# Routing tile by tile, first lists by products, biases in four row groups: a hybrid encoder layer with 32 experts

## The edit

- **Output stage.** The `w_out` products go token tile by token tile instead of column half by column half: first k = 0 to 3 for all four tiles, then k = 4 to 7 of tile 0, 1, 2, 3. Residual, norm, transposes, router and choice of a tile are placed between them.
- **First lists.** The lists of experts 0 and 1 are computed by comparing each token's rank with the slot number and a product with the token numbers; their gathers do not use the table. The table is scattered after them.
- **Biases.** The three bf16 parts of a bias, which were on 96 partitions and chosen by a selection matrix, are stored to DRAM early; each step loads 4 x 3 rows to partitions 0, 32, 64 and 96 and adds them by four matmuls over 3 partitions each. Their splitting stands before the output stage's merges, on 128 partitions of 512 instead of 96 of 2048 elements.
- **Dense bias of down.** It is split in high and low parts (one matmul over 96 rows) and placed between the first expert's products.
- **Weight loads.** Chunks after the ring's first six wait only for their buffers, not for the table and the first gather.

```diff
         def sp_moe(sp):
...
             for n in range(MRAW):
                 ahead(n)
-            sp.wait_ge(h2_ready, NT)
-            sp.dma_start(h2_d.rearrange("(t p) d -> p t d", p=P), h2[:]).then_inc(h2_stored, 16)
+            for t in range(NT):
+                sp.wait_ge(h2_ready, t + 1)
+                sp.dma_start(h2_d[t * P:(t + 1) * P, :], h2[t % 2][:]).then_inc(h2_stored[t % 2], 16)
+            sp.wait_ge(chunk_used, NCH)
+            sp.wait_ge(b_stored, 16)
+            sp_brow(0)
             for n in range(MRAW, MRAW + AHEAD):
...
-
-            sp.wait_ge(listed, 16 * NT * TOPK)
-            sp.dma_start(lists[:, 1:BLOCKS + 1, :], table_d.rearrange("(p b) f -> p b f", p=P)).then_inc(lists_in, 16)
-            G = rounds_of(sp)
-            sp.wait_ge(xe_in, 16)
             for n in range(MRAW + AHEAD, HEAD + CPM):
                 sp.wait_ge(m_hi_done, n - MRAW + 1)
                 sp.wait_ge(m_lo_done, n - MRAW + 1)
                 ahead(n)
+            G = rounds_of(sp)
+            sp.wait_ge(m_used, 1)
+            sp_brow(2)
             sp_matrix(sp, wu_rows, D, 1, CPM)
...
             with sp.Fori(2, G) as g:
                 now = sp.snap((g % E) * D)
                 before = sp.snap(((g - 1) % E) * D)
+                sp.wait_ge(m_used, chunk_no(g - 1, 0) + 1)
+                sp_brow(sp.snap((g % E) * 2))
                 sp_matrix(sp, wg_rows, now, g, 0)
...
+            def sp_brow(e2):
+                for r in range(4):
+                    sp.dma_start(brow[32 * r:32 * r + 3, :], bias_d[bass.ds(e2 + 64 * (r // 2) + r % 2, 1), :, :].rearrange(
+                        "a i c -> (a i) c")).then_inc(brow_in, 16)
...
         def act_moe(act, link):
...
-            for c in range(HEAD):
-                if c == MSPL:
-                    take_x(0)
-                    act.wait_ge(lists_in, 16)
-                split(0, c)
+            squares(0)
+            squares(1)
+            take_h2T(0)
...
+            take_x(0)
+            for c in range(2, HEAD):
...
                 split(0, c)
             sigmoid(0)
             take_x(1)
+            G = rounds_of(act)
+            act.wait_ge(lists_in, 16)
             with act.Fori(1, G) as g:
...
         def dve_moe(dve, link):
...
+            for t in range(NT - 1):
+                resid(t)
+                mean(t)
+                norm_rows(t)
+            choose(0)
+            resid(NT - 1)
+            mean(NT - 1)
+            norm_rows(NT - 1)
+            for t in range(1, NT):
+                choose(t)
+
+            dve.wait_ge(ranked, 1)
+            rank = ps[:, RANK_BANK, 0:NT * E].rearrange("p (t e) -> p t e", t=NT)
+            link(nc.vector.scalar_tensor_tensor(rank1[:], rank, 1.0, chosen[:], ALU.add, ALU.mult))
+            for e in range(2):
+                nc.vector.tensor_tensor(rmat[e][:], slot1[:].unsqueeze(1).to_broadcast([P, NT, P]),
+                                        rank1[:, :, e:e + 1].to_broadcast([P, NT, P]), ALU.is_equal).then_inc(built, 1)
...
+            for e in range(2):
+                dve.wait_ge(first_made, e + 1)
+                nc.vector.tensor_copy(gfast[:, e:e + 1], ps[:, LIST_BANK[e], 0:1]).then_inc(first_ready, 1)
...
+            split(0, 0)
+            take_x(0)
+            split(0, 1)
+            count_rounds()
+            dense_weights()
+            bias_low()
+            split(0, 2)
+            split(0, 3)
+            split(0, 4)
+            dense_low()
+            split(0, 5)
+            add_bias(0)
+            add_bias(1)
+            split(0, 6)
+            split(0, 7)
+            add_bias(2)
+            add_bias(3)
             take_gate(0)
...
         def pool_moe(pool):
...
+            gather_first(0)
+            pool.wait_ge(r_consts, 11)
+            pool.wait_ge(table_set, 16)
+            pool.wait_ge(x_turned, 1)
+            gather_first(1)
+            pool.wait_ge(rows_listed, 1)
+            for i in range(NT * TOPK):
+                pool.indirect_dma_start(out=table_d, out_offset=bass.IndirectOffsetOnAxis(ap=rowidx[:, i:i + 1].bitcast(U32), axis=0),
+                                        in_=rec[:, i, :], in_offset=None).then_inc(listed, 16)
+
+            pool.wait_ge(listed, 16 * NT * TOPK)
+            pool.dma_start(lists[:, 1:BLOCKS + 1, :], table_d.rearrange("(p b) f -> p b f", p=P)).then_inc(lists_in, 16)
...
         def pe_moe(pe):
...
+            pe_out_front(pe)
+            pe_out_tile(pe, 0)
+            pe_out_tile(pe, 1)
+            turn_h2(0)
+            pe_out_tile(pe, 2)
+            turn_h2(1)
+            route(0)
+            pe_out_tile(pe, 3)
+            turn_h2(2)
+            route(1)
+            route(2)
+            turn_h2(3)
+            pe.wait_ge(r_consts, 11)
+            for t in range(NT - 1):
+                rank_tile(t)
+            route(3)
+            rank_tile(NT - 1).then_inc(ranked, 1)
...
+            for e in range(2):
+                pe.wait_ge(built, e + 1)
+                for t in range(NT):
+                    mm = nc.tensor.matmul(ps[:, LIST_BANK[e], 0:2], rmat[e][:, t, :], tokid[:, t, :], start=t == 0,
+                                          stop=t == NT - 1)
+                mm.then_inc(first_made, 1)
...
+            def gate_up(g, between=None):
                 pe.wait_ge(x_lo, g + 1)
-                pe.wait_ge(sel_ready, g + 1)
+                pe.wait_ge(brow_in, 64 * (g + 1))
                 if not (isinstance(g, int) and g == 0):
                     pe.wait_ge(gate_taken, g)
-                product(g, 0, xT_hi, xT_lo, 0, 0)
-                if not (isinstance(g, int) and g == 0):
                     pe.wait_ge(up_taken, g)
-                product(g, CPM, xT_hi, xT_lo, 2, 1)
+                for r in range(4):
+                    nc.tensor.matmul(ps[:, r, :], oneb[32 * r:32 * r + 3, :], brow[32 * r:32 * r + 3, :], start=True, stop=False)
+                product(g, 0, xT_hi, xT_lo, 0, True, between)
+                product(g, CPM, xT_hi, xT_lo, 2, True, between)
```

More of the change, by code:

```diff
@@ L123, in hybrid_encoder_layer @@
             chunks.append((j, k0, per))
+    PCH = GROUPS[NPG]["chunks"][0]
+    WCH = len(chunks)
+    for k0 in (0, 4):
+        for j in (NPG + 4, NPG + 5):
+            GROUPS[j]["chunks"].append(len(chunks))
+            chunks.append((j, k0, 4))
     NCH = len(chunks)
-    PCH = GROUPS[NPG]["chunks"][0]
     w2 = {
@@ L260, in hybrid_encoder_layer @@
[L260 to L267, removed]
+    wohi = [at(f"wohi{i}", kb, [P, CH], F32R) for i, kb in enumerate((119, 127))]
+    wolo = [at(f"wolo{i}", kb, [P, CH], F32R) for i, kb in enumerate((135, 143))]
@@ new lines, in hybrid_encoder_layer @@
+    bsrc = at("bsrc", 71, [P, 512])
+    bpart = at("bpart", 73, [P, 3, 512], BF16)
+    padrec = at("padrec", 87, [P, BLOCKS, 4], I32)
+    h2 = [at(f"h2_{i}", 151 + 4 * i, [P, D]) for i in range(2)]
+    h2T = [at(f"h2T{i}", 159 + 4 * i, [P, KD, P]) for i in range(2)]
+    sq_row = at("sq_row", 167, [P, D])
+    gffn = at("gffn", 171, [P, D])
+    wr = at("wr", 111, [P, KD, E])
+    br = at("br", 112, [P, E])
+    logits = at("logits", 112.125, [P, NT, E])
+    top8 = at("top8", 112.625, [P, NT, 8])
@@ new lines, in hybrid_encoder_layer @@
+    idx8 = at("idx8", 112.75, [P, NT, 8], U32)
+    idxf = at("idxf", 112.875, [P, NT, 8])
+    wexp = at("wexp", 113, [P, NT, 8])
+    iota_e = at("iota_e", 113.125, [P, E])
+    pick = at("pick", 113.25, [P, NT, TOPK, E])
+    chosen = at("chosen", 115.25, [P, NT, E])
+    chosen_b = at("chosen_b", 115.75, [P, NT, E], BF16)
+    wdense = at("wdense", 116, [P, NT, E])
+    rowsel = at("rowsel", 116.5, [P, NT * TOPK])
+    rowidx = at("rowidx", 116.5625, [P, NT * TOPK], I32)
+    mcount = at("mcount", 116.625, [P, NT * TOPK])
@@ new lines, in hybrid_encoder_layer @@
+    over_k = at("over_k", 116.6875, [P, NT * TOPK])
+    rec = at("rec", 116.75, [P, NT * TOPK, 4], I32)
+    rank1 = at("rank1", 117, [P, NT, E])
+    wd3 = at("wd3", 117.5, [P, NT, 3, E])
+    ptmp = at("ptmp", 87, [P, NT, TOPK, E])
+    rmat = [at(f"rmat{i}", 89 + 2 * i, [P, NT, P]) for i in range(2)]
+    bd = at("bd", 95, [96, D], F32R)
+    wdT3 = at("wdT3", 99, [96, SEQ], F32R)
+    bdraw = at("bdraw", 103, [96, D])
+    gfast = at("gfast", 5.875, [P, 2], I32)
+    upper = at("upper", 6, [P, P], BF16)
@@ L1023, in pe_output @@
             pe.wait_ge(normed, HEADS)
-            for j in OJ:
-                k = GROUPS[j]["kind"]
+            for j in OJ[:4]:
                 if j == NPG + 1:
@@ L1028, in pe_output, with out_bank, pe_out_step, pe_out_front @@
                 pe_group(pe, j, oset_free)
+        def out_bank(t, n):
+            return 4 * ((OJ[4] + t // 2) % 2) + 2 * (t % 2) + n
+        RANK_BANK, COUNT_BANK = out_bank(0, 1), out_bank(1, 1)
+        LIST_BANK = [b for b in (4, 5, 0, 1, 2, 3) if b not in (RANK_BANK, COUNT_BANK)][:2]
+        def pe_out_step(pe, c, kk, t, n):
+            k = chunks[c][1] + kk
```

(130 more changed lines are left out.)

341 lines of the change are left out of this document (160 added, 181 removed).

## The computation

```python
h = rms_norm(x, g_mix); z = h @ w_in
merged = sigmoid(gA) * (diff_attention(z) @ w_o_diff) + sigmoid(gB) * (mla_attention(z) @ w_o_mla)
x = x + merged @ w_out                       # (512, 1024) @ (1024, 1024)
# moe_ffn on hf = rms_norm(x, g_ffn), 32 experts, top 4 of them for each token
top_val, top_idx = top_k(hf @ w_router + b_router, 4); top_w = softmax(top_val)
# for each expert e, over the rows xb of hf that chose it:
gate = minimum(xb @ w_gate[e] + b_gate[e], 7); up = clip(xb @ w_up[e] + b_up[e], -7, 7)
y = ((up + 1) * gate * sigmoid(1.702 * gate)) @ w_down[e] + b_down[e]
out = rms_norm(x + sum over the 4 experts of top_w * y, g_final)
```

## The kernel as it stood

| | us |
|---|---|
| median of 3 runs (2049.39 to 2053.23) | 2051.04 |
| the profiled execution | 2049.88 |
| its span | 2047.9 |
| TensorE busy in the span | 1882.9 (92%) |
| VectorE busy | 1453.6 (71%) |
| ScalarE busy | 1196.0 (58%) |
| GpSimd busy | 301.9 (15%) |
| mean granted clock of TensorE | 0.956 |

### One profiled run, no edit

One profiled execution on the slowest core, in us unless ns is written; L12 is line 12 of the kernel. 1 busy time (PEld: TensorE's weight loads), 2 busy tenths in 40 slices (PEclk: granted clock), 3 DMA queues, 4 the chain that ended last, 5 costly groups with the idle time before them and its releaser, 6 DMA issues.

```text
span 2047.9 us, 25247 instructions
## 1 busy us (share of the span) xinstructions
PE 1882.9 (92%) x8819; PEld 1538.8 (75%) x8819; DVE 1453.6 (71%) x1098; ACT 1196.0 (58%) x1052; POOL 301.9 (15%) x286
## 2 busy tenths in 40 slices
PE   6999998978788997389999999999999999999993
PEld 5888886756677875177888888888888888888883
DVE  4322313358788345658999999999999999999992
ACT  4222423368755212247777777777777677777772
POOL 0000000022342001403221111111111111111111
PEclk9999998988889999589999999999999999999997
DMA  5443334521122335259999999999999999999993
GB/s 189 133 154 109 124 103 131 186 100 60 61 66 85 138 125 188 74 223 393 398 386 395 387 384 381 381 373 383 370 390 373 378 377 376 384 371 381 371 352 113
DMA packets 183617, 529.67 MB, mean 259 GB/s; under 512 B 21459, under 2 KB 45174, under 8 KB 183574
## 3 DMA queue, kind: packets, MB, share of 16 engines
q1 hardware_dynamic: 168854, 485.26, 63.0%
q0 software_dynamic: 14720, 43.83, 7.7%
HBM read 495.71 MB, written 42.24 MB: 263 GB/s over the span
## 4 chain that ended last, share of the span: by engine, by line
PE 82%; DVE 5%; ACT 4%; issue 4%; DMA 2%; POOL 2%; SPq 0%; POOLq 0%; ACTq 0%; DVEq 0%
PE ps L1673 33%; PE ps L1676 17%; PE ps L445 4%; PE ps L447 4%; PE ps L446 4%; PE ps L452 4%; PE ps L454 4%; PE ps L453 4%; PE ps L1645 1%; PE ps L1660 1%; PE ps L1653 1%; POOL table_scratch L1523 1%; ACT probs L762 1%; DMA raw<-in_w_down 1%; DVE soft L854 1%
## 5 line engine op out<-in xcount | busy, mean ns | idle before, releaser
L1411 DVE TENSOR_TENSOR wlo<-raw,whi 128x2048 fp32r<-128x2048 f32 x128 | 293.1, 2291 | 41.8 <-ACT whi L1280 41.6
L404 DVE TENSOR_TENSOR wlo<-raw,whi 128x2048 fp32r<-128x2048 f32 (+2 forms) x48 | 105.2, 2192 | 303.9 <-ACT whi L398 303.4
L1411 DVE TENSOR_TENSOR mwlo<-mraw,mwhi 128x2048 fp32r<-128x2048 f32 x128 | 290.2, 2288 | 17.3 <-ACT mwhi L1280 16.2
L1411 DVE TENSOR_TENSOR mwlo<-raw,mwhi 128x2048 fp32r<-128x2048 f32 x128 | 287.3, 2286 | 3.0
L1280 ACT ACTIVATE whi<-raw 128x2048 fp32r<-128x2048 f32 x128 | 245.6, 1919 | 54.3 <-PE ps L1676 34.6
L1280 ACT ACTIVATE mwhi<-mraw 128x2048 fp32r<-128x2048 f32 x128 | 242.0, 1913 | 53.1 <-DMA mraw<-in_w_down 22.2
L398 ACT ACTIVATE whi<-raw 128x2048 fp32r<-128x2048 f32 (+2 forms) x48 | 88.1, 1838 | 289.5 <-PE ps L447 158.7
L1280 ACT ACTIVATE mwhi<-raw 128x2048 fp32r<-128x2048 f32 x128 | 241.6, 1912 | 9.2 <-PE ps L1676 5.9
L1673 PE MATMUL ps<-mwhi,xT_hi 128*128 128x512 f32 x760 | 241.1, 399 | 0.7 <-DVE mwlo L1411 0.7
L1676 PE MATMUL ps<-mwhi,xT_lo 128*128 128x512 f32 x760 | 234.6, 390 | 0.0
L1673 PE MATMUL ps<-mwlo,xT_hi 128*128 128x512 f32 x760 | 234.5, 390 | 0.0
(11 more groups left out here) (303 smaller groups left out, 3810.5 us busy)
## 6 DMA issues: line engine op xcount, KB each, us to landing
raw<-in_w_up SPq DMA_DIRECT2D x126, 1024.0 KB, 8.8
raw<-in_w_gate SPq DMA_DIRECT2D x66, 1024.0 KB, 9.4
mraw<-in_w_down SPq DMA_DIRECT2D x64, 1024.0 KB, 7.3
raw<-in_w_down SPq DMA_DIRECT2D x64, 1024.0 KB, 9.8
mraw<-in_w_gate SPq DMA_DIRECT2D x62, 1024.0 KB, 8.7
raw<-in_w_in SPq DMA_DIRECT2D x24, 1024.0 KB, 5.2
raw<-in_w_uq SPq DMA_DIRECT2D x18, 256.0 KB, 3.6
qkT_scratch<-ostage POOLq DMA_DIRECT2D x4, 1024.0 KB, 8.6
```

Of the source, the lines that this page charges most:

```text
L404: nc.vector.tensor_tensor(wlo[n % SPL][:, 0:per * w], raw[n % RAW][:, 0:per * w], whi[n % SPL][:, 0:per * w].bitcast(F32), ALU.subtract).t ...
L1411: nc.vector.tensor_tensor(mwlo[s][:], mraw[r][:], mwhi[s][:].bitcast(F32), ALU.subtract).then_inc(m_lo_done, 1)
```

## Measured

The kernel now needs 2.6% less time.

| | before | changed |
|---|---|---|
| median, us (4 runs each) | 2051.24 (2049.39 to 2053.23) | 1998.77 (1992.34 to 2000.07) |
| ratio to before, 95% interval | 1 | 0.9738 (0.9715 to 0.9761) |
| the profiled execution, us | 2049.88 | 1992.34 |
| its span, us | 2047.9 | 1990.5 |
| mean granted clock | 0.956 | 0.965 |

A forecast was written before the change was run, and what follows sets the result against it. The prediction took two stretches to matter: the handover, where engines stand idle, and the expert loop, where TensorE issues all the time. 2051 - 44 (handover) - 19 (loop) = 1988 us, between 1968 and 2008.

The forecast's parts named there:

- The first product near 821 us instead of 874: Handover to the experts: 14 us to the first list, 5 for the gather, 5 for turning and splitting.
- The second step only near 858 us, a gain of 44: Second expert's step: table scatters still gate ScalarE's loop, so it begins near 858 instead of 902 us, gaining 44.
- 19 us from the bias products in four row groups: Expert loop: four bias products take 0.23 instead of 0.91 us; 0.68 times 31 is 21 us, 19 should arrive.
- The loads leave room for it: Expert loop: loads at 377 GB/s against 395 when catching up, a floor near 33.7 us under the 35.35 us step.
- the way by which the kernel might have come out slower: Expert loop: four small bias loads per expert cost 2 us a step, 62 us, giving 2069 us; chance of slower 0.03.
- the loop's term: Expert loop: 19 us expected from the bias products in four row groups, out of 21 us.

## Looking back

### Why the prediction was right, and which term was too large

The kernel went from 2051.24 to 1998.77 us. The main cause is the handover from the output projection to the experts: from the last tile's residual addition to the turning of the first gathered rows it took 73.6 us before and 23.0 after. The rest is the bias products, worth 0.38 us in each expert step, 11.4 us over thirty steps.

**The first product near 821 us instead of 874.** Right: 821.09, but the closeness is partly chance. The terms given, 14 us to the first list, 5 for the gather and 5 for turning and splitting from 795, add up to 819. In the trace the last residual addition began earlier, at 793.75, the first list was ready 17.4 us after it instead of 14, and its rows were turned from 816.74 on. The two parts of this gain were separated by putting the first two gathers back behind the table: the stretch of 73.6 us is then 50.9, so routing tile by tile and the moved bias splitting are worth 22.7 us of it, and the lists by products 27.9. The bias splitting stood at 805.6 to 821.5 us on VectorE before, directly ahead of the choice of experts; it now takes 3.2 us of VectorE (667.6 to 670.8), on 128 partitions, while TensorE is at the output products. In the time of the kernel the lists are worth 23 to 24 us (2022.73 without them against 1998.77 and 1999.97): a few us less than at the first product, because without them the table is loaded before the second step begins, and that step is shorter (39.5 us instead of 45.5).

**The second step only near 858 us, a gain of 44.** Right in its sum. ScalarE waited for the reloaded table until 856.5, its splits began at 856.7, and TensorE's first weight product of the second step came at 861.0. The start of that step gained 49.9 us and the step gave back 6.3 (45.51 us instead of 39.18): 43.6. What it gave back is the gap ahead of that product: TensorE was idle for 7.28 us of the step, before for 0.44. In both kernels part of the step ran at the lower clock (mean granted clock 0.85 in the step, before 0.92). When ScalarE was let past that wait, its splits started 4 to 5 us earlier counted from the last residual addition, the second step was 4 to 5 us shorter, and in the traces 1.7 to 2.0 us of it reached the end. By the median that kernel took 1994.82 us, 4 to 5 less, within the scatter of the runs.

**19 us from the bias products in four row groups.** The mechanism was right and the size was off. The step fell from 35.35 to 34.97 us, and the thirty steps behind the second by 12.3 us. The overlap itself is as it was read from pairs of products on 64 partitions each, which go out together: with the same four products all on partitions 0 to 2 the step is 35.65 us, 0.68 more, and the kernel takes 2016.66 us. What the sum left out is the change of tile: four products in sequence over 3 partitions start 0.10 us later behind the transposes than over 128, and the next full products come 0.22 us later behind them. Read over all 128 partitions, 125 of them zero, the same four products in sequence gave 35.33 us. So the row groups gain 0.68 and the short tiles cost 0.32 of it, at every step; the 0.32 was measured with one group. For four groups no run separates it; their net gain over full height is 35.33 - 34.97 = 0.36 us. The pairs on 64 partitions, on which the term rested, show only the pace of pairs beside each other, not what stands before and behind them in a stream of full products. The Trainium skill, in TensorEngine Tiling (Array Packing), section Tiling Modes, says that changing the tiling mode drains TensorE. These runs agree with it, at 0.32 us for one excursion and back, though they show the delay and not a drain as such.

**The loads leave room for it.** Right: within a trace the steady steps are equally long to 0.01 us, and the transfers move 384 GB/s in them, between the 377 of the steady part and the 395 of the catching up before. That four small bias loads per expert would cost 2 us a step, the way by which the kernel might have come out slower, did not happen: with the same loads and the four products in sequence over 128 partitions the step is 35.33 us, that of the kernel before.

**The freed weight loads.** The prediction gave them nothing, and they are worth nothing here: with the hold put back the kernel took 1997.59 us against 1999.97. The chunks behind the first six wait for buffers that VectorE frees only after the first gather has landed: it landed at 816.7 us, and the seventh chunk was issued at 819.4.

**The sum.** 1988 us was forecast, 44 from the handover and 19 from the loop; 1998.8 were measured, within the range of 1968 to 2008 but 11 us above the forecast. In the two traces the sum is -49.9 + 6.3 - 12.3 - 1.5 (the tail) = -57.4 us, against 63 forecast; the loop's term, 7 us short, is all of the miss there, and the last 1.5 us, which were not forecast, make up a part of it. The rest of the 11 us is that the traced execution, at 1992.3 us, was the fastest of the four. A second trace of the same kernel spans 2003.3 us, and all of the 12.8 us more lie ahead of the last residual addition (806.9 against 793.8 us); behind it the two are alike (1196.4 and 1196.8 us to the end).

Not settled: how the 22.7 us divide between the routing under the output products and the moved bias splitting; neither was undone alone. Nor is it settled what moving the wait for the table to a later place is worth, 2 us by the traces or 4 to 5 by the medians.

### What to carry to other kernels

When a long chain of small steps is followed by a list or table that many transfers write, ask what the first consumer needs of it: the lists of two experts, made by small products, brought the first expert 28 us forward, and the table's scatters then ran under its products (820.9 to 850.2 us); only the reload, until 856.4, stood in the open. Small products in separate row groups do go out at once, but price the excursion: a few short ones between full-height products pay for the change of tile both ways, and here it took 0.32 of 0.68 us. Where such products go in sequence anyway, filling them up with zero rows to full height was the faster form here (35.33 us a step instead of 35.65). And follow a gain to the end before counting it: with the wait for the table moved to a later place the second step was 4 to 5 us shorter, and in the traces at most 2 us of it were left at the end.

### What the runs showed of the hardware that was not expected

- The height of the tile alone changes the step: 35.65 us on 3 partitions, 35.33 on 128, with the same four products in sequence both times.
- Four products in separate row groups cost less than in one, but not a quarter: from the first of them to the next low-part products 0.90 us pass in four groups and 1.55 in one. The two full products between take about 0.45 us, the pace of such pairs elsewhere in the step, so the four cost 0.45 and 1.10 us, a factor of 2.4.
- GpSimd's sixteen table scatters take 1055 ns each when VectorE has next to nothing to do, and 1544 ns when it runs its splits, up to 3.02 us for one. In the lines by form, of the run that gathers by the table and of the changed kernel:

```profile
L1679 POOL DMA_INDIRECT table_scratch<-rec,rowidx x16 | 16.9, 1055 | 16.1 <-DVEq L1515 11.5 <-issue 4.6
```

```profile
L1694 POOL DMA_INDIRECT table_scratch<-rec,rowidx x16 | 24.7, 1544 | 4.9 <-issue 4.9
```

  The Trainium skill, in SBUF — State Buffer, section SBUF: two separate sides, says that GpSimd and VectorE share a pair of ports by an exclusive lock, taken among others by VectorE's operations with two SBUF inputs against a GpSimd operation that reads SBUF. The splits have two SBUF inputs and last 2.29 us, and the two rows agree with it. No run took the splits away alone, but the timeline of the kernel before holds both cases:

```profile
838.07 4.49 DVE L1411 TENSOR_TENSOR wlo<-raw,whi 128x2048 fp32r<-128x2048 f32 x2 [3.96 <-ACT whi L1280]
838.27 2.92 POOL L1523 DMA_INDIRECT table_scratch<-rec,rowidx  x1 [0.30 <-issue]
...
843.16 2.29 DVE L1417 TENSOR_TENSOR x<-x,ps 128x2048 f32<-128x2048 f32 x1 [0.59 <-PE ps L1634]
843.70 0.96 POOL L1523 DMA_INDIRECT table_scratch<-rec,rowidx  x1 [0.30 <-issue]
```

  Under a split a scatter took 2.92 us with the transfers at 1% of their time; under an addition of the same length, one of whose inputs is in PSUM, it took 0.96 us with the transfers busy throughout. So it is the split and not the transfers that goes with the longer scatter.
- Executions of one kernel differ by 13 us up to the last residual addition (793.75 and 806.89 us) and by 0.3 us behind it; 11.5 of the 13 us lie ahead of the bias splitting already. A change that acts late in a kernel is better measured from a mark in the trace than by the whole time.
